# Value weights asked for earlier and awaited by quarter; the keys' latent turned between the two halves of the queries' product

### What does this kernel compute?

```python
# first attention (16 heads of 64, forget gates)
proj = xn @ w_in                      # 1024 x (3*1024 + 16)
v = proj[..., 2048:3072]              # the value products
...
# second attention: shared latent keys and values, latent queries
a = rmsnorm(h, kv_norm) @ w_kv_a      # 1024 x 288
c_kv = rmsnorm(a[..., :256], ckv_norm)
k_rope = rope(a[..., 256:], positions)
k_nope = c_kv @ w_uk ; v = c_kv @ w_uv
c_q = rmsnorm(xn @ w_dq, cq_norm)     # 1024 x 768
q = c_q @ w_uq                        # per pair of heads in the kernel
```

### What does the change do?

SyncE asks for slot 2 (2 MB of value weights) right behind x, ahead of the gains and the gate's weights. `row_thirds` for the value products waits for one quarter of the split before each pair of k in its first row tile, instead of for all four. In the second attention the rotation and the turn of the keys' latent stand between the two row tiles of the queries' latent product; the first pair's projections no longer stand behind a wait for all banks, and the first pair's queries wait for banks 0, 1 and 2 one after the other. The first pair's w_uq is asked for before its w_uk. `grown_group` is unchanged; its matmuls are not written through `first`.

```diff
             sp.dma_start(H[:], x_in).then_inc(sem("x_here"), 16)
+            fill(2, (slot(2, KC, 512), rows(fw, 2048, 2560)))
             for name, src in GAINS:
...
             sp.dma_start(BF[:], a["fox_b_f"].to_broadcast([P, 16])).then_inc(sem("wf_here"), 16)
-            fill(2, (slot(2, KC, 512), rows(fw, 2048, 2560)))
             sp.dma_start(CT[:, P:], a["consts"][:, P:]).then_inc(sem("const_here"), 16)
...
-            kq(rows(w_uq, 0, 2 * P), w_uk[:, :, 0:P])
+            qk(rows(w_uq, 0, 2 * P), w_uk[:, :, 0:P])
...
-            def row_thirds(s, banks, X, n, between=None, loads=1):
-
-                parted(s, n, loads)
+            def row_thirds(s, banks, X, n, between=None, loads=1, by_quarter=False):
+
+                if by_quarter:
+                    T.add(here[s], 16)
+                else:
+                    parted(s, n, loads)
                 for t in range(NT):
                     take(banks[t])
-                    group(ps[:, banks[t], :], tile_thirds(X, t, s, range(KC))).then_inc(full["v"][banks[t]], 1)
+                    for k in range(KC):
+                        if by_quarter and t == 0 and k % 2 == 0:
+                            pe.wait_ge(split[s], T.next(split[s]))
+                        for n_, (l, r) in enumerate(tile_thirds(X, t, s, [k])):
+                            m = pe.matmul(ps[:, banks[t], :], l, r, start=(k == 0 and n_ == 0), stop=(k == KC - 1 and n_ == 2))
+                            if k < KC - 1:
+                                first(m)
+                    m.then_inc(full["v"][banks[t]], 1)
...
-            row_thirds(2, (0, 1), XHL, 4, between=logits_back)
-            row_thirds(3, (2, 3), XHL, 4, between=summed)
+            row_thirds(2, (0, 1), XHL, 4, between=logits_back, by_quarter=True)
+            row_thirds(3, (2, 3), XHL, 4, between=summed, by_quarter=True)
...
                     T.add(free["a"][b])
+                if t == 0:
+                    evacuated(4)
+                    take(5)
+                    pe.matmul(ps[:, 5, 0:S], const("rot"), KRT, start=True, stop=True).then_inc(full["v"][5], 1)
+                    T.add(free["v"][5])
+                    turned(KVA, 2)
             release(1)
             release(2)
-            evacuated(4)
-            take(5)
-            pe.matmul(ps[:, 5, 0:S], const("rot"), KRT, start=True, stop=True).then_inc(full["v"][5], 1)
-            T.add(free["v"][5])
-            turned(KVA, 2)
             evacuated(0)
...
             turned(KVA, 6, (0, 1, 2))
-            evacuated(0, 1, 2, 4, 5, 6, 7)
-
-            def mla_proj():
+
+            def mla_proj(grown=False):
...
-                    m = group(ps[:, 0, hh * S:(hh + 1) * S], ((slot(0, 6, 2 * P)[:, k, P * hh:P * hh + P], CQT[:, k, :]) for k in range(6)))
+                    pairs = [[(slot(0, 6, 2 * P)[:, k, P * hh:P * hh + P], CQT[:, k, :])] for k in range(6)]
+                    m = grown_group(ps[:, 0, hh * S:(hh + 1) * S], pairs) if grown else group(ps[:, 0, hh * S:(hh + 1) * S], sum(pairs, []))
...
+            mla_proj(grown=True)
             pe.wait_ge(sem("krope_ready"), T.next(sem("krope_ready")))
-            mla_proj()
+            evacuated(4, 5, 6, 7)
             mla_scores(0)
```

### What did one profiled run look like?

The page is one execution under the profiler, slowest core; times in us unless marked ns, Lnnn a source line. Parts: engine busy times, 40 slices in busy tenths (PEclk is TensorE's granted clock), DMA queues, the critical chain, the costliest instruction groups (busy, mean ns, idle before and its releaser), DMA issues.

```text
span 1866.0 us, 22201 instructions
## 1 busy us (share of the span) xinstructions
PE 1674.0 (90%) x7627; PEld 1172.8 (63%) x7627; DVE 1029.5 (55%) x2419; ACT 528.9 (28%) x1077; POOL 342.0 (18%) x296
## 2 busy tenths in 40 slices
PE   6998999988999998999999999789887977888877
PEld 5887999857769997785675685444443433444333
DVE  6555555532355555356535101587676777766775
ACT  2444444312344442333220011122121212222222
POOL 3450000000000000000000000334434344444440
PEclk9999999998999998999999999998999899899989
DMA  6534656312536662333404431499999999999997
GB/s 204 182 91 126 190 180 202 130 35 68 190 116 191 189 190 92 104 123 112 181 23 155 148 137 48 192 418 421 421 421 421 421 421 421 421 420 421 422 421 305
DMA packets 205765, 437.38 MB, mean 234 GB/s; under 512 B 10608, under 2 KB 136976, under 8 KB 171792
## 3 DMA queue, kind: packets, MB, share of 16 engines
q0 software_dynamic: 36864, 268.45, 34.6%
q1 hardware_dynamic: 168848, 168.20, 28.0%
HBM read 435.54 MB, written 1.05 MB: 234 GB/s over the span
## 4 chain that ended last, share of the span: by engine, by line
PE 72%; DMA 15%; DVE 8%; issue 3%; ACT 1%; POOL 0%; another core or an unknown queue 0%; DVEq 0%; SPq 0%; ACTq 0%
PE ps L527 36%; DMA OT<-in_peer_uv,IX 13%; PE ps L1387 12%; PE ps L716 6%; PE ps L1176 3%; PE ps L1033 3%; PE ps L1046 3%; PE ps L691 2%; PE ps L558 2%; DVE SLOT L2611 2%; DMA SLOT<-in_peer_uv,IX 2%; PE ps L533 1%; PE ps L1125 1%; DVE AR L2289 1%; DMA SLOT<-in_w_uq_by_pair 1%
## 5 line engine op out<-in xcount | busy, mean ns | idle before, releaser
L1841 POOL DMA_INDIRECT SLOT<-in_peer_uv,IX x128 | 137.8, 1076 | 1316.3 <-DVE IX L2605 1069.8
L1387 PE MATMUL ps<-SLOT,AR 128*128 128x512 f32 x512 | 268.1, 681 | 93.9 <-ACT AR L1759 93.9
L1387 PEld LDWEIGHTS ps<-SLOT,AR 128*128 128x128 f32 x512 | 110.2, 220 | 245.5 <-issue 133.4
L527 PEld LDWEIGHTS ps<-ARH 128*128 128x128 f32 x1920 | 233.0, 192 | 1.5
L527 PE MATMUL ps<-ARH 128*128 128x256 f32 x1920 | 233.5, 283 | 0.0
L2611 DVE SCALAR_TENSOR_TENSOR SLOT<-SLOT,V 128x1024 f32<-128x1024 f32 x128 | 153.3, 1225 | 74.4 <-DMA SLOT<-in_peer_uv,IX 72.4
L1975 DVE TENSOR_TENSOR ARH<-SLOT,ARH 128x2048 fp32r<-128x2048 f32 (+1 forms) x88 | 154.1, 1756 | 47.8 <-ACT ARH L1470 31.0
L1387 PE MATMUL ps<-AR 128*128 128x512 f32 x320 | 142.5, 594 | 9.1 <-ACT AR L1759 9.1
L716 PE MATMUL ps<-ARH 128*128 128x512 f32 x528 | 123.9, 390 | 0.0
L1753 ACT ACTIVATE AR<-AR 128x4 f32<-128x4 f32 (+1 forms) x66 | 13.5, 205 | 373.2 <-DVE SLOT L2611 184.9
L1387 PEld LDWEIGHTS ps<-AR 128*128 128x128 f32 x320 | 59.8, 190 | 81.4 <-issue 64.3
(11 more groups left out here) (414 smaller groups left out, 2509.1 us busy)
## 6 DMA issues: line engine op xcount, KB each, us to landing
SLOT<-in_w_gate SPq DMA_DIRECT2D x44, 512.0 KB, 4.0
SLOT<-in_w_up SPq DMA_DIRECT2D x44, 512.0 KB, 5.3
SLOT<-in_w_down SPq DMA_DIRECT2D x44, 512.0 KB, 5.7
SLOT<-in_w_in SPq DMA_DIRECT2D x9, 2048.0 KB, 9.0
SLOT<-in_fox_w_in SPq DMA_DIRECT2D x16, 512.0 KB
SLOT<-in_w_ckv SPq DMA_DIRECT2D x4, 2048.0 KB
XT<-in_w_pq_by_head SPq DMA_DIRECT2D x8, 1024.0 KB
SLOT<-in_w_uq_by_pair SPq DMA_DIRECT2D x8, 768.0 KB
```

What stands on the lines that cost most here:

```text
L527: m = pe.matmul(outp, l, r, start=(n_ == 0), stop=(n_ == len(pairs) - 1))
L1387: m = pe.matmul(ps[:, b, :], DIAG[:, j, :], v_row(j)[:, c * 512:(c + 1) * 512], start=False, stop=closing)
L1841: pool.indirect_dma_start(PAIR[j], None, pairs, bass.IndirectOffsetOnAxis(IX[:, t, j:j + 1], 0)).then_inc(gathered[j], 16)
```

### What were the times without the change?

| what | value |
|---|---|
| median of 3 runs | 1861.09 us (1860.82 to 1868.03) |
| profiled execution: its time, its span | 1868.48 us, 1866.0 us |
| PE busy | 1674.0 us, 90% of the span |
| PE share of the chain of work that ended last | 72% (DMA 15%, DVE 8%) |
| mean granted TensorE clock | 0.957 |
| x (1 MB): asked for at 1.20 us, first reader | 6.37 us |
| DMA rate in slices of 1.25 us, 5 to 8.75 us | 216, 55, 81 GB/s |
| DMA rate in the eight slices after that | 341, 375, 405, 420, 480, 432, 407, 365 GB/s |
| release that lets w_uq of the second pair be asked for | asked 416.47 us, on the chain for 4.64 us |
| scores of the first pair start on PE | 415.75 us |

### What did the forecast say?

TensorE sets the end in both places, so its idle time there counts: 1.4 us at the start plus about 2.0 net ahead of the second attention, 3.4 of 1861.09, giving 1857.7 us, range 1853.5 to 1862.5.

### What happened to the run time?

New time over old: 0.9972, so close to no change.

| | kernel before | changed kernel |
|---|---|---|
| median of 17 runs each | 1865.03 us (1860.59 to 1869.30) | 1860.13 us (1857.10 to 1863.09) |
| ratio | | 0.9972, 95% interval 0.9962 to 0.9982 |
| profiled execution: time, span | 1868.48, 1866.0 us | 1863.09, 1860.6 us |
| mean granted TensorE clock of that span | 0.957 | 0.959 |

The change gains 4.9 us by the medians, 0.28% by the ratio.

A forecast was written before the change was run, and what follows sets the result against it.

The forecast's parts named there:

- The start: the products were to begin at 22.2 us, 1.4 earlier: Start of kernel: value products begin after VectorE's first quarter, at 22.2 us instead of 23.55; 1.4 us gained.
- the slip of the start's chain behind the 2 MB of weights: Start: gains queue behind 2 MB, arriving near 12 us; turn, norm and VectorE's first quarter slip some 2.9 us.
- GpSimd's earlier casts set nothing: Start: GpSimd's casts, begun at 15.22 us before, come earlier and set nothing; no time counted.
- The early request costs TensorE time, waiting by quarter repays it: Start: gains behind 2 MB cost some 2.9 us; quarters awaited singly would alone give 4.3; 1.4 us gained.
- The second attention: 3.2 us gained at its first scores: Ahead of second attention: TensorE's idle 1.96 us before the values and 1.24 before the first pair's projections go.
- Part given back, 1.15 us, so 2.0 net: Second pair's w_uq: asked for one carrier (0.75 us) later, behind 128 KB more (about 0.4 us); net about 2.0 us.
- The rival that x would share the engines with the 2 MB: Start: x lands some 4 us later, gains later still, eating both gains; about 1863.5 us; no chance of its own given.

### Why was the prediction right or wrong?

The forecast was 3.4 us less than the kernel before; 4.9 were measured (ratio 0.9972, interval 0.9962 to 0.9982), and 1860.13 us lies in the range given. The direction and the size held, the reason for the start's part did not.

**The main cause.** The change gains in two places. At the start it closes a pause of TensorE, 4.87 us long before the value products and 0.49 after, and so TensorE's granted clock no longer falls to 1.2 GHz where these products begin (0.66 of full between 20 and 30 us before, 1.00 after). With this part alone the median was 4.1 us lower (ratio 0.9982, 0.9965 to 0.9998). Ahead of the second attention it takes out TensorE's idle time of 1.96 and 1.24 us and gives part of it back: that stage is 1.7 us shorter in every trace with the new order (about 45.1 us against 46.8), and with this part alone the median was 2.3 us lower (0.9988, 0.9976 to 1.0001). The two ratios together make 0.30%, the whole change 0.28%.

That the clock brings the first attention's scores forward is shown by the kernel before with five useless matmuls in that pause: the products began no earlier (23.76 us against 23.61), and the first scores came at 54.50 instead of 56.30 us. For the whole kernel it is only likely: the median was 2.2 us lower, but that interval (0.9974 to 1.0001) includes no change.

**The start: the products were to begin at 22.2 us, 1.4 earlier.** Wrong. They began at 23.62, where they had begun before. The mis-sized term is the slip of the start's chain behind the 2 MB of weights: put at 2.9 us, it measured 4.40 (VectorE's low quarters from 17.85 to 22.25). The weights were there at 12.12 us, but the gains, ten small transfers asked for behind them, were read at 13.82 and not near 12; why they took 1.70 us more stays open. With one quarter of VectorE's work, 1.37 us, the sum comes out: 17.85 + 4.40 + 1.37 = 23.62. The slip ate the whole of what waiting by quarter gives at that place. The 1.13 us by which the first attention's scores still came earlier is the clock's 2.0 less 0.85 of waits for the later quarters. The sum held neither term, though the trace of before had the 4.87 us pause and a first matmul of 0.80 us, 0.47 in the changed kernel, to show the first. That 1.13 lies near the forecast 1.4 is chance. The prediction also had GpSimd's earlier casts set nothing; VectorE's quarters took 6.31 us in the changed kernel and 5.47 with the start's part alone, and whether the casts did that stays open.

**The early request costs TensorE time, waiting by quarter repays it.** Right for the start. Request and waits were each tried with and without the other, and the first attention's first scores came at 56.01 us with neither, 53.81 with the waits alone, 60.10 with the request alone and 55.17 with both. With the request alone the kernel was 7 us slower than the changed kernel. But as a way to a faster kernel, putting the request back failed: with the waits and no early request the whole took 1863.09 us, 3 more than the changed kernel, at a mean granted clock of 0.9575 against 0.9614. The intervals of the two ratios just touch. In its trace TensorE waits 1.82 us for the gates' sums and the clock falls behind that. This stretch accounts for 1.8 us of clock (0.06 of 30 us) out of some 7 (0.0039 of 1860 us); where the rest comes from stays open.

**The second attention: 3.2 us gained at its first scores.** Right: 3.08 (5.71 us ahead there, 2.63 ahead as the stage began). **Part given back, 1.15 us, so 2.0 net.** Right in mechanism, a little small. The second pair's weights can be asked for only when matmuls have carried the releases of the first pair's slots, and the first pair's queries' product, as rewritten, carries none. That cost 1.36 us, of which 1.05 in the request for w_uq and 0.31 in its transfer, and the net was 1.7. With the releases carried by that product the stage was 1.5 us shorter still, and that kernel had the lowest median, 1857.57 us, though its interval overlaps the changed kernel's.

**The rival that x would share the engines with the 2 MB.** It did not happen: x was read at 6.38 us, 6.37 before. The page "DMA: Bandwidth & Descriptors" of the Trainium skill says in its section "Two DMAs through the same engine are not ordered" that within one queue of one DMA engine descriptors start in order but are pipelined; that x kept its time and the gains lost 5.8 us agrees.

**The baseline.** The forecast counted from 1861.09 us, the median of three; seventeen runs of the same kernel gave 1865.03. So a forecast difference of 3.4 and a measured one of 4.9 stand behind 1857.7 and 1860.13.

### What carries over to other kernels?

A pause of TensorE can cost twice: its own length, and the half clock of the matmuls behind it. Here 4.87 us of pause cost 2.0 us more in the 24 matmuls behind it. Look at the granted clock in the windows behind each pause, and count a closed pause as both; moving earlier work later can be worth as much as starting later work sooner. Large transfers asked for ahead of small ones delay all that the small ones feed: here the gains came 5.8 us later, and 1.70 us of that lay between the first reader of the large one (12.12) and the first reader of the small ones (13.82), which the rate alone does not give. And a group of matmuls that is rewritten must still carry the releases that hang on it; here leaving that out cost 1.5 us of the 3.1 gained.

For differences this small, use the mean granted clock of each run: 0.001 of it was about 1 us here, the runs lay between 0.954 and 0.965, and it explains 60% of the variance between runs of the same kernel.

### What was not expected of the hardware?

The pause of 4.6 to 4.9 us was followed by half clock in all three traces that had it (granted clock 0.66, 0.66 and 0.74 between 20 and 30 us), and not there in the five where it was under 1 us or filled. Shorter pauses were followed by half clock in some traces and not in others. All eight have the same 2.87 us pause near 160 us, and the turn of 32 matmuls behind it took 3.84 us in three of them and 5.3 to 5.5 us in the other five (5.27 in the kernel before), at least 1.4 us apart at the same code. The three are those with both the early request and the waits by quarter, and these kernels also have the three highest mean clocks (0.9614 to 0.9622). So this stretch may be part of what the changed start gains in the whole; one trace of each kernel does not show it.

GpSimd's casts and VectorE's subtractions seem to slow each other. The four low quarters of slot 2 took VectorE 5.47 us where GpSimd's casts for slot 3 began at 24.89, late among them, and 6.31 in the changed kernel, where they began at 23.90; the four of slot 3, mostly beside casts, took 8.5 to 9.4 us for the same shapes. No run here isolates it.
